# A decoder step on one core: the samples' attention as one batch of 64 rows, and two thirds of the adaLN product moved into later stages

**Profiler page.** One profiled execution on the slowest core, in us unless ns is written; L12 is line 12 of the kernel. 1 busy time (PEld: TensorE's weight loads), 2 busy tenths in 40 slices (PEclk: granted clock), 3 DMA queues, 4 the chain that ended last, 5 costly groups with the idle time before them and its releaser, 6 DMA issues. The chain is left out here.

```text
span 4252.8 us, 35672 instructions
## 1 busy us (share of the span) xinstructions
PE 3163.2 (74%) x11696; PEld 1682.1 (40%) x11696; DVE 2168.9 (51%) x3377; ACT 888.9 (21%) x2196; POOL 1250.7 (29%) x1081
## 2 busy tenths in 40 slices
PE   5549666565788989885978777777777778777776
PEld 1129622563444556773543232223332323222321
DVE  0111253207777766334435555556666666565553
ACT  0000111112113435112012222222222222222222
POOL 0000000003444541121233343333444444344332
PEclk7779855787889999897999999999999999999998
DMA  9978733568999997785879999999999999999997
GB/s 358 409 264 273 240 105 97 176 226 325 358 384 365 392 356 249 259 301 195 306 287 422 422 422 421 422 422 422 421 422 422 422 422 422 422 422 422 422 422 317
DMA packets 408145, 1470.85 MB, mean 346 GB/s; under 512 B 43261, under 2 KB 231013, under 8 KB 267241
## 3 DMA queue, kind: packets, MB, share of 16 engines
q0 software_dynamic: 150352, 1092.11, 62.4%
q1 hardware_dynamic: 232866, 364.09, 24.6%
q10 hardware_dynamic: 24824, 13.37, 1.1%
HBM read 1434.43 MB, written 39.86 MB: 347 GB/s over the span
## 5 line engine op out<-in xcount | busy, mean ns | idle before, releaser
L2203 PE MATMUL exp_acc<-slots_v,exp_diag 128*128 128x512 f32 x1600 | 758.2, 620 | 259.2 <-ACT exp_diag L2143 246.2
L2203 PE MATMUL exp_acc<-exp_v_more,exp_diag 128*128 128x512 f32 x1568 | 748.1, 628 | 217.4 <-ACT exp_diag L2143 214.5
L498 DVE CUSTOM_DVE_ANT_0 slots_u<-slots_u,exp_h_odd 128x2048 f32<-128x2048 f32 x256 | 586.8, 2292 | 538.0 <-DMA slots_u<-in_expert_u_dram,experts 535.4
L498 DVE CUSTOM_DVE_ANT_0 slots_u<-slots_u,slots_h 128x2048 f32<-128x2048 f32 x256 | 585.0, 2289 | 247.3 <-DMA slots_u<-in_expert_u_dram,experts 215.4
L2053 POOL DMA_INDIRECT slots_u<-in_expert_u_dram,experts x392 | 381.3, 973 | 1056.2 <-DVE slots_dots L498 967.4
L1565 PE MATMUL front_low<-front_hT,front_w 128*128 128x384 f32 x1408 | 499.7, 506 | 113.8 <-DMA front_w<-in_w_in_dram 110.2
L2203 PEld LDWEIGHTS exp_acc<-slots_v,exp_diag 128*128 128x128 f32 x1600 | 297.8, 195 | 719.0 <-ACT exp_diag L2143 405.5
L2203 PEld LDWEIGHTS exp_acc<-exp_v_more,exp_diag 128*128 128x128 f32 x1568 | 299.0, 198 | 665.3 <-issue 457.1
L504 ACT ACTIVATE slots_gelu<-slots_dots 128x1 f32<-128x1 f32 x520 | 105.6, 203 | 1644.3 <-DVE slots_dots L498 1631.3
L485 POOL DMA_INDIRECT slots_u<-in_expert_u_dram,experts x120 | 236.9, 1974 | 670.0 <-DVE slots_sum L518 632.7
L518 DVE SCALAR_TENSOR_TENSOR slots_sum<-slots_v,slots_weight,slots_sum 128x2048 f32<-128x2048 f32 x116 | 272.0, 2345 | 242.9 <-ACT slots_weight L511 242.9
(11 more groups left out here) (336 smaller groups left out, 2542.9 us busy)
## 6 DMA issues: line engine op xcount, KB each, us to landing
ada_w<-in_w_ada_dram SPq DMA_DIRECT2D x48, 2048.0 KB, 23.8
proj_w<-in_w_in_dram SPq DMA_DIRECT2D x22, 2048.0 KB, 8.1
front_w<-in_w_in_dram SPq DMA_DIRECT2D x22, 2048.0 KB, 29.5
out_w<-in_w_out_dram SPq DMA_DIRECT2D x16, 2048.0 KB, 8.3
route_w<-in_w_q_dram SPq DMA_DIRECT2D x16, 2048.0 KB
slots_u<-in_expert_u_dram,experts POOLq DMA_INDIRECT x512, 17.3
exp_h_s<-h_d SPq DMA_DIRECT2D x8, 1024.0 KB, 9.7
mix_k_s<-in_cache_kv_dil_dram SPq DMA_DIRECT2D x24, 256.0 KB
```

The source lines that it names most:

```text
L498: self.nc.vector.tensor_tensor_reduce(u, u, h2, 1.0, 0.0, ALU.mult, ALU.add, self.dots[:, e:e + 1])\
L2203: last = nc.tensor.matmul(acc[:, c * N:(c + 1) * N], lhsT, rows[:, c * N:(c + 1) * N], **flags)
```

**Starting point.**

| | before |
|---|---|
| time, median of 3 runs | 4250.6 us (4250.1 to 4261.91) |
| time of the profiled execution / its span | 4254.69 / 4252.8 us |
| stage `ada` | 0 to 277.4 us |
| stage `proj1` | 277.4 to 499.8 us |
| stage `mix1` | 499.8 to 717.1 us, samples alone from about 566 us |
| stage `out1` | 717.1 to 847.9 us |
| stage `route1` | 847.9 to 940.0 us |
| from there to the end | 940.0 to 4252.8 us |
| PE / DVE / ACT / POOL busy | 74 / 51 / 21 / 29% of the span |

**Task.**

```python
def ada_mod(c, w_ada, b_ada):                       # c: 8 samples + 1 prompt, w_ada: 2048 x 12288
    m = (jax.nn.silu(c) @ w_ada + b_ada)[:, None, :]
    return jnp.split(m, 6, axis=-1)

def dilated_attn_sample(q, k, v, buf, window, dil):
    kall = jnp.concatenate([buf[:, :, 0], k], axis=1)
    vall = jnp.concatenate([buf[:, :, 1], v], axis=1)
    idx = nbuf + jnp.arange(T)[:, None] - dil * jnp.arange(J + 1)[None, :]
    s = jnp.einsum('bthd,btjhd->bthj', q, kall[:, idx]) * (hd ** -0.5)
    m = jnp.max(s, axis=-1, keepdims=True); p = jnp.exp(s - m); den = jnp.sum(p, axis=-1, keepdims=True)
    return jnp.einsum('bthj,btjhd->bthd', p / den, vall[:, idx]), (m + jnp.log(den))[..., 0]

def decoder_layer(x, c, wl, bufs):
    sh1, sc1, gt1, sh2, sc2, gt2 = ada_mod(c, w_ada, b_ada)
    h = rms_norm(x, norm_g[0]) * (1 + sc1) + sh1
    mix, kv_rows, gv = token_mixers(h, w_in, ...)   # w_in: 2048 x 5632
    x = x + gt1 * rms_norm(mix @ w_out, norm_g[1])
    h = rms_norm(x, norm_g[2]) * (1 + sc2) + sh2
    x = x + gt2 * rms_norm(peer(h, w_q, sub_keys, expert_u, expert_v), norm_g[3])
```

**Modification.** The adaLN product becomes a class that works on a range of chunks. Stage `ada` does 4 chunks of 12 and leaves the transposed condition in a buffer that stays. Stage `proj1` takes 6 chunks (24 parts of 2 MB, one behind each chunk of w_in, three behind the last) with a buffer for one chunk, and `route1` takes 2 chunks (8 parts, one behind each chunk of w_q). The loops over chunks in both are unrolled.

In `mix1` the eight samples are no longer worked off in pairs. The values of all samples are loaded by 24 transfers that GpSimd issues ahead of its masks, the keys by SyncE. VectorE multiplies and sums one sample's scores behind each head of the prompt tile. Then there is one transpose, one softmax over 64 rows (sample and head) and 24 products of 32 columns each with the samples' values; a mask keeps each row's own head, and six products sum the rows of a sample. The score and the probability of a sample's own key change their layout through a small scratch tensor.

```diff
+ADA_FIRST, ADA_SECOND = 2 * Modulation.PER, 3 * Modulation.PER
+ADA_THIRD = Modulation.CHUNKS - ADA_FIRST - ADA_SECOND
 # class Modulation
+    def load(self, eng, i, q):
+        after(eng, self.part_used[q], i - self.buffers + 1)
+        c, k = self.first + i, slice(q * self.KP, (q + 1) * self.KP)
+        eng.dma_start(self.w[:, i % self.buffers, k], self.w_view[:, k, c * self.WIDE:(c + 1) * self.WIDE])\
+           .then_inc(self.w_in[i % self.buffers][q], 16)
+    def multiply(self, pe, i, q):
+        pe.wait_ge(self.w_in[i % self.buffers][q], 16 * (i // self.buffers) + 16)
+        for k in range(q * self.KP, (q + 1) * self.KP):
+            for g in range(self.SIDE):
+                last = self.nc.tensor.matmul(self.banks[i % len(self.banks)][self.rows(g), 0:self.N], self.condT[:, k, :],
+                                             self.w[:, i % self.buffers, k, g * self.N:(g + 1) * self.N],
+                                             start=(k == 0), stop=(k == KD - 1))
+        last.then_inc(self.part_used[q], 1)
 # projection_stage, SyncE
+            for n in range(ada.PARTS):
+                ada.load(sp, 0, n)
+            for c in range(CHUNKS):
+                if c + 2 < CHUNKS:
+                    product.wait_for(sp, product.full, c + 1)
+                    load(c + 2)
+                for n in parts_at(c):
+                    if n + ada.PARTS < PARTS:
+                        ada.load(sp, n // ada.PARTS + 1, n % ada.PARTS)
+                product.wait_for(sp, product.used, c + 1)
 # projection_stage, TensorE
+            for c in range(CHUNKS):
+                pe.wait_ge(w_ready[c % 2], 16 * (c // 2) + 16)
+                product.multiply(pe, c, c % 2)
+                for n in parts_at(c):
+                    ada.multiply(pe, n // ada.PARTS, n % ada.PARTS)
 # routing_stage: SyncE, TensorE
+                if ada:
+                    ada.load(sp, c // ada.PARTS, c % ada.PARTS)
...
+                    if ada:
+                        ada.multiply(pe, (2 * i + j) // ada.PARTS, (2 * i + j) % ada.PARTS)
 # mixer_stage, GpSimd
+            for b in range(NS):
+                for g in range(GROUPS):
+                    pool.dma_start(v_s[:, b, g * GW:(g + 1) * GW], cached(g, b, 1)).then_inc(sv_in[b], 16)
             pool.wait_ge(S["g_const"], 16 * (4 + 2 * GM_HEADS))
 # mixer_stage, VectorE
+            dve.wait_ge(S["own_in"], 16)
+            c.link(nc.vector.tensor_tensor(own[:, 1], own[:, 0], own[:, 1], ALU.mult))
...
                     if h >= 2:
                         finish(r, h - 2)
+                    product_of(h)
+                    if h:
+                        sums_of(h - 1)
...
-            def sample_pair(i):
...
-            if samples:
-                repeat(dve, NS // 2, sample_pair)
+            sums_of(NS - 1)
 # mixer_stage, TensorE
+            for half in range(2):
+                for g in range(GROUPS):
+                    for s in range(STRIPS):
+                        b = half * STRIPS + s
+                        if g == 0:
+                            pe.wait_ge(sv_in[b], 16 * GROUPS)
+                        last = nc.tensor.matmul(mixed_in[half][g][s * P // STRIPS:(s + 1) * P // STRIPS],
+                                                pT[:, g, b], v_s[:, b, g * GW:(g + 1) * GW], start=True, stop=True)
+                last.then_inc(S["s_mixed"], 1)
+            for half in range(2):
+                pe.wait_ge(S["s_masked"], half + 1)
+                for g in range(GROUPS):
+                    last = nc.tensor.matmul(psS[0:NS, g], sample_of_row[:, half], prod[:, half, g * GW:(g + 1) * GW],
+                                            start=(half == 0), stop=(half == 1))
+            last.then_inc(S["s_summed"], 1)
```

More of the change, by code:

```diff
@@ new lines, in rows, with load_vectors @@
+    def rows(self, g):
+        return slice(32 * g, 32 * g + ROWS)
+    def load_vectors(self, eng):
+        lo, hi = self.first, self.first + self.count
+        b_view = self.b_ada[0:1, :].rearrange("a (c g n) -> a g c n", g=self.SIDE, n=self.N)
+        n_view = self.norm_g.rearrange("a s (h g n) -> a g s h n", g=self.SIDE, n=self.N)
+        for g in range(self.SIDE):
+            eng.dma_start(self.bias[self.rows(g)], b_view[:, g, lo:hi].to_broadcast([ROWS, self.count, self.N]))\
+               .then_inc(self.vectors_in, 16)
+            for i, s in enumerate(self.scaled_by):
+                eng.dma_start(self.gains[self.rows(g), i],
+                              n_view[:, g, self.GAIN_OF[s]].to_broadcast([ROWS, self.PER, self.N]))\
+                   .then_inc(self.vectors_in, 16)
@@ new lines, in fold @@
+    def fold(self, dve, i):
+        if i == 0:
+            dve.wait_ge(self.vectors_in, 16 * self.SIDE * (1 + len(self.scaled_by)))
+        dve.wait_ge(self.chunk_done, i + 1)
+        section, half = (self.first + i) // self.PER, (self.first + i) % self.PER
+        for g in range(self.SIDE):
+            last = self.nc.vector.tensor_tensor(self.mods[self.rows(g), i], self.banks[i % len(self.banks)][self.rows(g), 0:self.N],
+                                                self.bias[self.rows(g), i], ALU.add)
+        last.then_inc(self.biased, 1)
+        dve.wait_ge(self.biased, i + 1)
+        if section not in self.GAIN_OF:
+            dve.sem_inc(self.folded, 1)
+            return
+        for g in range(self.SIDE):
+            own = self.mods[self.rows(g), i]
+            gain = self.gains[self.rows(g), self.scaled_by.index(section), half]
+            if section in (SC1, SC2):
+                last = self.nc.vector.scalar_tensor_tensor(own, own, 1.0, gain, ALU.add, ALU.mult)
+            else:
+                last = self.nc.vector.tensor_tensor(own, own, gain, ALU.mult)
+        last.then_inc(self.folded, 1)
@@ new lines, in store, with wait_stored @@
+    def store(self, eng):
+        eng.wait_ge(self.folded, self.count)
+        view = self.mods_d.rearrange("r s (h g n) -> r g (s h) n", g=self.SIDE, n=self.N)
+        for g in range(self.SIDE):
+            eng.dma_start(view[:, g, self.first:self.first + self.count], self.mods[self.rows(g)])\
+               .then_inc(self.stored, 16)
+    def wait_stored(self, eng):
+        eng.wait_ge(self.stored, 16 * self.SIDE)
+ADA_FIRST, ADA_SECOND = 2 * Modulation.PER, 3 * Modulation.PER
+ADA_THIRD = Modulation.CHUNKS - ADA_FIRST - ADA_SECOND
@@ L133, in modulation_stage @@
         act_c = m.sb("act_c", [ROWS, D])
[L134 to L138, removed]
         psT = m.ps("psT", [P, KD, ROWS])
         acc = [m.ps(f"acc{j}", [P, 512]) for j in range(2)]
[L141 to L144, removed]
+        ada = Modulation(m, nc, condT, w_ada, b_ada, norm_g, mods_d, 0, ADA_FIRST, 2, acc)
+        c_in, silu_done, turned, condT_ready = (m.sem(s) for s in ("c_in", "silu_done", "turned", "condT_ready"))
         block = m.block()
-        def section_of(c):
-            return c // PER
         @block.sync
@@ L153, in _ @@
             sp.dma_start(cond[NS:ROWS, :], c_prompt[:, :]).then_inc(c_in, 16)
[L154 to L159, removed]
+            for i in range(ada.count):
+                for q in range(ada.PARTS):
+                    ada.load(sp, i, q)
         @block.gpsimd
@@ L163, in _ @@
             identity(nc, pool, ident, ident_made)
[L164 to L170, removed]
+            ada.load_vectors(pool)
         @block.scalar
@@ L175, in _ @@
             nc.scalar.activation(act_c[:], cond[:], ACT.Silu).then_inc(silu_done, 1)
[L176 to L181, removed]
+            ada.store(act)
+            ada.wait_stored(act)
         @block.tensor
@@ L190, in _ @@
             pe.wait_ge(condT_ready, 1)
[L191 to L201, removed]
+            for i in range(ada.count):
+                for q in range(ada.PARTS):
+                    ada.multiply(pe, i, q)
         @block.vector
@@ L206, in _ @@
             nc.vector.tensor_copy(condT[:], psT[:]).then_inc(condT_ready, 1)
[L207 to L228, removed]
+            for i in range(ada.count):
+                ada.fold(dve, i)
 def bcast(row, n):
@@ L317, in wait_for, with projection_stage @@
             after(eng, sems[b], c)
[L320 removed]
+def projection_stage(nc, name, tiles, ident, x_prompt, x_sample, mods_d, w_in, proj_d, kT_d, ada_inputs):
     CHUNKS = WIN // CK
@@ L348, in projection_stage @@
         kperm_set, kperm_stored = m.sem("kperm_set"), m.sem("kperm_stored")
+        ada = Modulation(m, nc, *ada_inputs, mods_d, ADA_FIRST, ADA_SECOND, 1, [m.ps("ada_acc", [P, 512])])
+        PARTS = ada.count * ada.PARTS
+        parts_at = lambda c: range(c, c + 1) if c < CHUNKS - 1 else range(c, PARTS)
         block = m.block()
@@ L359, in _, with load @@
                         load_mods(sp, mods_d, section, vectors, mod_in)
[L361 to L365, removed]
-                for t, (at, n, _) in enumerate(tiles):
[L367 to L377, removed]
+            def load(c):
```

(89 more changed lines are left out.)

277 lines of the change are left out of this document (108 added, 169 removed).

**Predicted.** Each touched stage has its own limit: ada DMA, proj1 TensorE turning DMA-bound, mix1 latency. From 4250.6 us, minus 54 for the moved product and 65 for mix1, it predicted 4131 us, range 4090 to 4170 us.

**Outcome.** The kernel now needs 4.4% less time.

| | before | after |
|---|---|---|
| time, median | 4251.02 us (4250.1 to 4261.91) | 4064.78 us (4063.3 to 4072.08) |
| ratio, 95% interval | | 0.956 (0.954 to 0.9579) |
| span of the profiled execution | 4252.8 us | 4070.0 us |
| stage `ada` | 277.4 us | 101.4 us (-176.0) |
| stage `proj1` | 222.4 us | 287.4 us (+65.0) |

The kernel is 186 us faster. The forecast had 4131 us, 119 us less than before.

What follows compares the result with a forecast made beforehand.

Steps and rivals of the forecast that it cites:

- step 4: In mix1 the samples' old rounds, about 150 us at clock 0.50 and DMA share 0.30, are a latency-bound chain.
- Step 1: In stage ada, DMA-bound at 20.9 us a chunk, eight of twelve chunks leave: about 164 us less.
- Step 2: proj1 turns DMA-bound at about 12.0 us a chunk: 3 to 4 us more for each of 22, about 80 us.
- Step 3: In route1 the same sum, from DMA share 0.78, gives 3 to 4 us on 8 chunks, about 30 us more.
- step 7: In mix1 one tail of about 38 us stands behind the heads: softmax, 24 products, mask, sums and store.
- Step 5: In mix1 VectorE scores eight samples under the prompt's heads, 1.75 + 1.75 us each: about 25 us more there.
- Step 6: In mix1 masks and gMLP start 15 to 20 us later, behind 24 GpSimd transfers; own scores add 4 us.
- The rest keeps its pace: Everything behind 940 us keeps its DMA-bound pace.
- The unfavourable case: proj1 and route1 pay the full 164 us and mix1 loses its whole gain: about 4265 us; chance of slower 0.02.

**Why the prediction was wrong.**

The direction was right and the size was not: 119 us less were forecast, 186 us were measured (4251.0 to 4064.8 us, ratio 0.956), outside the range of 4090 to 4170 us. The main causes of the measured outcome are two, about equal and independent. In the mixing stage four serial rounds over pairs of samples (150.5 us behind the prompt's heads) became one tail of 23.9 us, which nets 98 us: with the new mixing stage alone the kernel took 4150.3 us (ratio 0.975), and 120.5 us of that in the stage. Its largest item is TensorE's narrow products: 48 of them one behind the other, 86 us at half clock, became 24 that run four abreast and 6 sums, 12.2 us. And two thirds of the adaLN product moved from a stage that had nothing else to do into two stages with idle bandwidth (273 and 249 GB/s, where the first stage had moved 402), which nets 88 us: with the moved product alone the kernel took 4164.5 us (ratio 0.979). What failed in the forecast is the reading of the old samples' stage as waits (step 4) and the size of four terms: the first stage (by 12 us), the two stages that turned DMA-bound (by 15 and 6.5 us), the scores under the heads (by 14 us) and the tail behind them (by 14 to 16 us). All of these misses have one sign. The terms below are from stage bounds of the profiled executions and add up to 182.8 us, the difference of the spans.

**Step 1: eight of twelve chunks leave the first stage, 164 us less.** Measured 176.0 us. The eight chunks themselves went as forecast: 20.6 us each before, 165 us. The rest was not in the sum. VectorE reached the first chunk 9.0 us earlier (31.9 against 41.0 us), and the stage's end came 2.4 us sooner behind the last chunk. What the stage also lost are two thirds of the bias rows and three quarters of the gain rows, small transfers that shared the DMA engines with the first weights. That these are the cause is argued from the order of the transfers only; no run changed them.

**Step 2: in the first projection DMA would need 12.0 us per chunk, so 80 us more.** Measured 65.0 us. The step that failed is the arithmetic on the DMA share: a share of 0.84 at 273 GB/s was taken as work, 6.9 us of each 8.2, to which 5.1 us were added. The pair of loads and the stores of a chunk (4.33 MB) took 10.9 us at 401 GB/s (fourteen chunks in 152.0 us). A share is time in which packets are under way, and it did not grow with the bytes: 0.84 at 273 GB/s, 1.06 at 401, so 0.0031 per GB/s before and 0.0026 after. Bytes over the rate of the stage that had been saturated (4.33 MB over 402 GB/s) give 10.8 us. The Trainium skill, in Perfetto Trace Analysis, section Identifying the Most-Contended Engine, says to judge DMA by HBM utilization, the bytes moved against a peak that its section Engine Utilization puts at 358 GB/s for a core, "instead of occupancy (since 16 DMA engines make occupancy misleading)". On the share this trace agrees: at 273 GB/s it left 16%, but the rate was 128 GB/s, about a third, below the 401 GB/s that the stage then carried. On the peak the measurement decides: 401 and 402 GB/s were moved here, more than the 358 GB/s that the Trainium skill gives, so the measured rate is the one to compare with.

That the stage would turn from bound by TensorE to bound by DMA was right, if by little. With three quarters of the moved matrix products left out of this stage and all transfers kept, fourteen chunks took 153.0 us instead of 152.0, still at 401 GB/s, and the stage 283.6 instead of 287.4 us. Of the 65 us, 45 are the slower pace between the third weight load and the last (8.25 to 10.64 us per load, nineteen of them), 6 the later start of that loop and 14 its end, where three parts follow the last chunk. The forecast had 3 to 4 us per chunk, where 2.4 were measured, and gave the start and the end no price of their own; these 20 us hid more than half of its error in the pace, which is luck.

**Step 3: the same in the first routing, 30 us more.** Measured 23.5 us, at 374 GB/s instead of 249; the same error of the share, smaller because there are 8 chunks.

**Step 4: the samples' old rounds are a latency-bound chain.** This failed, and it hid the largest item. The forecast read the low DMA share and the low clock as waiting; but TensorE had been busy for 95.67 of 146 us there, 86 of the 150.5 us with 48 products of a single stationary column, 1.79 us each. With half of those products left out of the old stage the kernel took 4206.7 us (ratio 0.989) and the stage 166.6 instead of 217.2 us: they were work on the critical path, not waits. The forecast took the whole 150 us out all the same, so that this error cost nothing in that term of the sum. That it led to the high price of the new tail (step 7) is likely, but not shown, as that price was not split.

**Step 5: the scores under the prompt's heads cost 25 us.** Measured 10.6 us. Their price was right (1.75 and 1.75 us per sample; eight times that is 28 us, where the forecast put down 25), but they were added as if VectorE had no time to spare. It had been busy for 13.3 of the 27.8 us of the heads; now it is busy for 37.6 of 38.4. Of its 24.2 us of new work 13.6 went into gaps. With the scores put behind the heads instead, the heads fell back to 28.0 us, 29.9 us of scores stood behind them, and the stage took 139.4 instead of 119.6 us. So by the stage bounds 20 of the 98 us are this overlap and 78 the batch; the median of the whole kernel rose by more, 32.5 us, while the spans of the two profiled executions differ by 14.7 us.

**Step 6: late masks and the samples' own scores cost 20 us ahead of the heads.** Measured 18.4 us (57.3 against 38.9). The size was right and the mechanism only in part. GpSimd took 12.75 us for its 24 loads, as forecast, but then waited 4.25 us more for a small load that landed late beside 6 MB of values, and VectorE waited 3.57 us for the samples' own rows, the wait that ended last. With the values issued behind the masks the part took 45.5 us and the stage 107.5 instead of 119.6 us. What that order does not give back, 6.6 us, is near VectorE's new work in this part (4.3 us more busy time than before); the rest of it is not traced.

**Step 7: a tail of 38 to 40 us behind the heads.** Measured 23.9 us. The forecast didn't split this term. The samples had run at a granted clock of 0.50, and nothing in the forecast let it rise; in the tail it was 0.69 from 490 to 497 us and 1.00 from 497 to 504 us. An estimate from the old price of 1.79 us at half clock: 24 products four abreast and 6 alone would be 6 x 1.79 + 6 x 1.79 = 21.5 us. They took 12.2 us, so about 9 us of the miss of 14 to 16 are the clock. The other 5 to 7 us are not traced to a single operation.

**The rest keeps its pace.** Right: the part from the front stage on took 3312.8 and 3316.1 us.

**The unfavourable case.** The forecast gave 4265 us for the case that the move nets nothing and the mixing stage gains nothing. By its own terms that is the old time, 4251 us; the other 14 us stand in no term. Neither happened: both parts gained, each by itself.

Steps 5 and 7 give 30 of the 33 us by which the mixing stage was missed (98 us against 65); steps 1 to 3 give 34 us (88 us against 54).

**What to carry to other kernels.**

How much a stage can take on is read from bytes per second against a stage that is saturated, not from its DMA share; and the gaps of an engine are subtracted before work is added to it. A sum over partitions by products with one stationary column is dear where it is repeated for each small problem (here 48 times 1.79 us): several problems side by side in the array, and one batch for the softmax around them, cost 24 us where four rounds cost 150 (52.5 us where the scores, which the rounds also did, stood behind the heads too). Before many loads are issued early, the small loads that the stage's first operations wait for should be in the queue: here that order was worth 12 us of the mixing stage.

**What the runs showed of the hardware.**

**TensorE stayed at half clock in stretches in which it had no gap.** In the samples of the kernel before, products over 128 rows and over 8 rows alternate. Two stretches in which TensorE had no gap:

```profile
582.80:593.60 10.80, 10.79 (x12) 0.50 (x12) 4.08 (x8) 0.00 (x0) 0.00 (x0) 0.50 0.82 268
595.20:606.00 10.80, 10.76 (x13) 0.53 (x13) 2.73 (x5) 0.00 (x0) 0.00 (x0) 0.50 0.45 149
```

The granted clock is 0.50 (1.2 GHz) in both, with TensorE busy for all of 10.8 us. With the 8-row products left out, the same place reads:

```profile
585.20:590.00 4.80, 4.17 (x6) 0.55 (x6) 4.66 (x9) 0.58 (x1) 0.00 (x0) 0.69 0.64 187
591.00:594.00 3.00, 3.00 (x9) 0.58 (x9) 2.68 (x5) 0.00 (x0) 0.00 (x0) 1.00 0.97 352
```

TensorE did less and was granted 1.00 (2.4 GHz). The products left over fell from 1.79 to 0.91 us. The tail of the kernel after, which has no 8-row product, shows the same rise:

```profile
490.00:497.00 7.00, 6.55 (x47) 1.88 (x51) 1.95 (x4) 0.00 (x0) 0.00 (x0) 0.69 0.03 2
497.00:504.00 7.00, 6.04 (x24) 1.07 (x12) 4.91 (x8) 0.00 (x0) 0.00 (x0) 1.00 0.03 1
```

The 8-row products can't be the whole account, though. In the kernel before, the prompt's heads have none, and TensorE was at 0.50 there for 19 us without a gap:

```profile
541.00:560.00 19.00, 19.00 (x82) 17.09 (x82) 8.18 (x26) 6.73 (x18) 0.00 (x0) 0.50 0.00 0
```

What in the work of these stretches kept the clock at the lower level was not tested; that it rose when the 8-row products were left out is what the run shows.

**Four products of 32 columns run side by side.** In the tail eight of them, 512 columns each, took 1.89 us, 0.24 us each; in the kernel with half of the old sums one product with a single column took 0.91 us at clock 1.00. That is a factor of 3.9. The Trainium skill, in TensorEngine Tiling (Array Packing), section When to Use Tiling, gives four-fold column tiling where the stationary operand is 32 wide; this trace agrees.
